# Combine stage of a diffusion trunk: rows scaled by ScalarE and gated by GpSimd, norms and modulations issued one tile later

**Trace summary.** How to read it: one execution, slowest core, us unless ns; L and a number is a source line. 1 busy time by engine, 2 the same in 40 slices (tenths; PEclk the granted TensorE clock), 3 DMA queues, 4 the chain that set the end, 5 groups by cost and what they waited for, 6 DMA issues and landing times. The chain is left out here.

```text
span 2649.6 us, 36219 instructions
## 1 busy us (share of the span) xinstructions
PE 2446.0 (92%) x13882; PEld 1461.9 (55%) x13882; DVE 960.0 (36%) x1848; ACT 583.2 (22%) x1357; POOL 413.0 (16%) x412
## 2 busy tenths in 40 slices
PE   4999989989999999999779999998999999989995
PEld 2445644456557655655445556545655765555552
DVE  1423411373105523622365143127410552352226
ACT  2221200250014103122132212016101410312221
POOL 0004300012000300133410051000300030013333
PEclk7999999999998999999979999999999999989997
DMA  8441036200444131489653110211022413055985
GB/s 323 148 159 57 22 139 221 74 1 32 145 150 124 36 105 37 185 331 405 252 217 113 68 36 33 83 38 35 32 88 80 124 36 105 36 193 210 374 344 213
DMA packets 170685, 357.96 MB, mean 135 GB/s; under 512 B 35652, under 2 KB 57260, under 8 KB 170548
## 3 DMA queue, kind: packets, MB, share of 16 engines
q1 hardware_dynamic: 129812, 267.70, 28.1%
q10 hardware_dynamic: 22176, 46.37, 5.0%
q0 software_dynamic: 18560, 42.01, 4.2%
HBM read 333.70 MB, written 47.48 MB: 144 GB/s over the span
## 5 line engine op out<-in xcount | busy, mean ns | idle before, releaser
L228 PE MATMUL ps<-hT,ring 128*128 128x512 f32 x512 | 231.8, 606 | 6.5 <-PEq L1140 2.7
L237 PE MATMUL ps<-ring,hT 128*128 128x512 f32 x480 | 210.2, 594 | 5.1 <-PEq L1184 4.1
L2499 PE MATMUL ps<-ring,mixT 128*32 128x256 f32 x2688 | 212.5, 379 | 1.5 <-DMA ring<-in_w_e_up 1.1
L1222 POOL TENSOR_TENSOR mix_S<-ring 128x512 f32<-128x512 f32 x16 | 25.3, 1579 | 1084.2 <-POOLq L1359 541.1
L2499 PEld LDWEIGHTS ps<-ring,mixT 128*32 128x32 f32 x2688 | 119.3, 110 | 92.4 <-issue 18.9
L228 PEld LDWEIGHTS ps<-hT,ring 128*128 128x128 f32 x512 | 96.9, 194 | 131.7 <-issue 131.6
L237 PEld LDWEIGHTS ps<-ring,hT 128*128 128x128 f32 x480 | 89.8, 190 | 114.6 <-issue 112.7
L1271 PE MATMUL ps<-late,ring 128*128 128x320 f32 x512 | 145.9, 444 | 7.6 <-PEq L1359 3.9
L2377 PE MATMUL ps<-ring,mixT 128*128 128x512 f32 x320 | 142.5, 605 | 7.6 <-PEq L1184 4.4
L1271 PEld LDWEIGHTS ps<-late,ring 128*128 128x128 f32 x512 | 98.9, 194 | 52.3 <-issue 13.8
L2517 PE MATMUL ps<-ring,ex_hidT 128*32 128x512 f32 x768 | 116.9, 607 | 0.8 <-DMA ring<-in_w_e_down 0.8
(11 more groups left out here) (472 smaller groups left out, 4181.0 us busy)
## 6 DMA issues: line engine op xcount, KB each, us to landing
ring<-in_w_in SPq DMA_DIRECT2D x18, 2048.0 KB, 9.2
ring<-in_w_gate SPq DMA_DIRECT2D x12, 2048.0 KB, 10.1
ring<-in_w_e_down SPq DMA_DIRECT2D x48, 512.0 KB, 15.7
ring<-in_w_e_gate SPq DMA_DIRECT2D x40, 512.0 KB, 7.8
ring<-in_w_e_up SPq DMA_DIRECT2D x40, 512.0 KB, 9.1
co_yg<-y_rows SPq DMA_DIRECT2D x40, 512.0 KB, 5.7
mixT<-in_w_ada ACTq DMA_DIRECT2D x8, 2048.0 KB, 8.6
da_ada_w<-in_w_ada ACTq DMA_DIRECT2D x8, 2048.0 KB, 8.8
```

The costliest lines, as they stand in the source:

```text
L228: pe.matmul(lat, wide[:, k, c], hT[:, k, CTX:TOK], start=(k == 0), stop=(k == kt_n - 1))
L237: last = pe.matmul(out, cx.hT[:, k, tok(t)], wide[:, k, :], start=(k == 0), stop=(k == KT - 1))
L1222: pool.tensor_tensor(s1, a21, a22, ALU.add).then_inc(name("sums"), 1)
L2499: ins = pe.matmul(ps[rows, 2 + b, 0:2 * P].rearrange("p (g f) -> p g f", g=2), xT[:, b, k, rows], ew[:, :, k, :], start=(k == 0), stop=(k ...
```

**Old kernel.**

- time, median of 3 runs: 2659.22 us (2653.51 to 2660.6)
- profiled execution, its own time: 2651.42 us
- its span in the trace: 2649.6 us
- granted TensorE clock, mean: 0.961
- busy: TensorE: 2446.0 us (92%)
- busy: VectorE: 960.0 us (36%)
- busy: ScalarE: 583.2 us (22%)
- busy: GpSimd: 413.0 us (16%)

**Reference program.**

```python
def rmsnorm(x, g):
    xf = x.astype(jnp.float32)
    y = xf * lax.rsqrt(jnp.mean(xf * xf, axis=-1, keepdims=True) + EPS)
    return (y * g.astype(jnp.float32)).astype(x.dtype)
...
    # end of moe_ffn: the weighted sum of four expert rows per token, and the shared expert
    return (routed + shared).reshape(bn, l, d)
...
def trunk_layer(x, cvec, p, layer, ctx=None):
    ...
    h = rmsnorm(x, p["g_pre1"]) * (1.0 + sc1) + sh1        # the next layer begins so
    ...
    x = x + g2 * rmsnorm(moe_ffn(h2, p), p["g_post2"])     # the combine stage ends so
```

**Modification.** In tiles 0 to 3 the one VectorE instruction that scaled and gated a tile becomes two: a ScalarE copy with the inverse norm as its scale, and a GpSimd multiplication with the gate row, ahead of GpSimd's addition. VectorE keeps the reciprocal (`invert`), which now stands inside the `rows` of the next tile, and it keeps scaling, gating and adding for the last tile (`last_rows`). ScalarE scales tile t-1 after it has squared tile t, and squares `x` of a tile one tile later than before. VectorE issues `norm` one tile later, and `modulate_high` also. TensorE's order is unchanged.

```diff
--- before.py
+++ after.py
@@ -2943,20 +2943,28 @@
                 act.activation(fs[:, 4, t:t + 1], fs[:, 3, t:t + 1], ACT.Sqrt, scale=1.0 / D,
                                bias=cx.eps[:, :]).then_inc(sem("n1_rms"), 1)
 
+            def scale_rows(t):
+
+                act.wait_ge(sem("co_inverse"), t + 1)
+                act.activation(acc[:, t, :], acc[:, t, :], ACT.Copy, scale=fs[:, 2, t:t + 1]).then_inc(
+                    sem("co_scaled"), 1)
+
             square_rows(0)
             square_rows(1)
-            square_x(0)
+            scale_rows(0)
             for t in range(2, TILES):
                 square_rows(t)
-                square_x(t - 1)
-                if more:
-                    if t == 2:
+                scale_rows(t - 1)
+                square_x(t - 2)
+                if more and t >= 3:
+                    if t == 3:
                         act.wait_ge(sem("co_mods"), 1)
-                    modulate_low(act, t - 2)
+                    modulate_low(act, t - 3)
+            square_x(LAST - 1)
             square_x(LAST)
             if more:
-                modulate_low(act, LAST - 1)
-                modulate_low(act, LAST)
+                for t in range(LAST - 2, TILES):
+                    modulate_low(act, t)
 
         @block.gpsimd
         def _(pool):
@@ -2966,8 +2974,12 @@
                 pool.tensor_tensor(gpost[:, g, :], gpost[:, g, :], m.gbias, ALU.add).then_inc(sem("co_biased"), 1)
                 pool.wait_ge(sem("co_biased"), g + 1)
                 pool.tensor_tensor(gpost[:, g, :], gpost[:, g, :], m.ggain, ALU.mult).then_inc(sem("co_gate"), 1)
+            pool.wait_ge(sem("co_gate"), 2)
             for t in range(LAST):
                 pool.wait_ge(sem("co_scaled"), t + 1)
+                pool.tensor_tensor(acc[:, t, :], acc[:, t, :], gpost[:, min(t, 1), :], ALU.mult).then_inc(
+                    sem("co_gated"), 1)
+                pool.wait_ge(sem("co_gated"), t + 1)
                 pool.tensor_tensor(x[:, t, :], x[:, t, :], acc[:, t, :], ALU.add).then_inc(sem("x2_ready"), 1)
 
         @block.sync
@@ -3002,10 +3014,17 @@
                 ins = dve.tensor_scalar(diag[:, t, :], cx.ident, m.gates[:, 0, t:t + 1], None, ALU.mult)
             ins.then_inc(sem("co_diag"), 1)
 
+            def invert(t):
+
+                dve.wait_ge(sem("co_rms"), t + 1)
+                dve.reciprocal(fs[:, 2, t:t + 1], fs[:, 1, t:t + 1]).then_inc(sem("co_inverse"), 1)
+
             def rows(t):
 
                 a = acc[:, t, :]
                 for k in range(1, TOP_K):
+                    if t and k == 2:
+                        invert(t - 1)
                     n = t * TOP_K + k
                     dve.wait_ge(sem(f"yg_ready{n % BUFS}"), 16 * (n // BUFS + 1))
                     if k == 1:
@@ -3027,18 +3046,14 @@
                         dve.wait_ge(sem("yg_used"), n + 1)
                 dve.sem_inc(sem("co_done"), 1)
 
-            def scale_rows(t):
-
-                dve.wait_ge(sem("co_rms"), t + 1)
-                step(dve, dve.reciprocal(fs[:, 2, t:t + 1], fs[:, 1, t:t + 1]))
-                if t == 0:
-                    dve.wait_ge(sem("co_gate"), 2)
-                dve.scalar_tensor_tensor(out=acc[:, t, :], in0=acc[:, t, :], scalar=fs[:, 2, t:t + 1],
-                                         in1=gpost[:, min(t, 1), :], op0=ALU.mult, op1=ALU.mult).then_inc(
-                    sem("co_scaled"), 1)
-                if t == LAST:
-                    dve.wait_ge(sem("co_scaled"), t + 1)
-                    dve.tensor_tensor(x[:, t, :], x[:, t, :], acc[:, t, :], ALU.add).then_inc(sem("x2_last"), 1)
+            def last_rows():
+
+                invert(LAST)
+                dve.wait_ge(sem("co_inverse"), TILES)
+                dve.wait_ge(sem("co_gate"), 2)
+                step(dve, dve.scalar_tensor_tensor(out=acc[:, LAST, :], in0=acc[:, LAST, :], scalar=fs[:, 2, LAST:TILES],
+                                                   in1=gpost[:, 1, :], op0=ALU.mult, op1=ALU.mult))
+                dve.tensor_tensor(x[:, LAST, :], x[:, LAST, :], acc[:, LAST, :], ALU.add).then_inc(sem("x2_last"), 1)
 
             def norm(t):
 
@@ -3065,15 +3080,15 @@
                 dve.wait_ge(sem("co_mods_in"), 80)
                 finish_mods(cx, dve, 0, m.mods).then_inc(sem("co_mods"), 1)
                 dve.wait_ge(sem("co_mods"), 1)
-            rows(1)
-            scale_rows(0)
-            for t in range(2, TILES):
+            for t in range(1, TILES):
                 rows(t)
-                scale_rows(t - 1)
-                norm(t - 2)
                 if t >= 3:
-                    modulate_high(t - 3)
-            scale_rows(LAST)
+                    norm(t - 3)
+                if t >= 4:
+                    modulate_high(t - 4)
+            last_rows()
+            norm(LAST - 2)
+            modulate_high(LAST - 3)
             norm(LAST - 1)
             modulate_high(LAST - 2)
             norm(LAST)
```

**After the run.** New time over old: 1.0049, so close to no change.

The changed kernel takes 2669.84 us (median of 8 runs, 2663.23 to 2678.19) against 2656.89 us for the kernel before (8 runs, 2648.05 to 2664.94). The ratio is 1.0049, with a 95% interval of 1.0025 to 1.0073: about 13 us slower. The profiled execution took 2673.75 us.

The account below looks back on a forecast made before the run. VectorE, held up by GpSimd's addition, was taken to pace layer 1, and the turns to set layer 0's end. 9 + 3 = 12 us, less 1, gave 2670 us, 0.4% slower, range 2661 to 2679.

Parts of the forecast that it names:

- its larger term: Layer 0's combine stage: later norms put the first turn behind rows(3) and four turns behind the last rows; 9 us later.
- The first turn moves by some 5.5 us and the last rows by about 5.: Layer 0, TensorE: norm(0) behind rows(3) moves the first turn from 1346.5 to about 1352, the last rows to about 1366.
- Behind the last rows stand a norm, a modulation and four turns in series, and the layer ends 9 us later.: Layer 0's end: 1366 + 2 + 23, and about 2 of waits for GpSimd, is 1393 against 1383.9.
- GpSimd's instruction and VectorE's additions of rows run in turn.: Layer 1: VectorE's two additions took 3.49 us beside GpSimd's 2.34 us instruction, 2.60 without, as if they waited for it.
- So a tile's turn in layer 1 grows by some 1 us, over two tiles.: Layer 1: VectorE loses about 1.3 us per tile, GpSimd gains about 2.34; a turn grows some 1 us, about two tiles.
- The last GpSimd pair starts late because the last tile's square and a copy come first; layer 1 loses about 3 us.: Layer 1's end: GpSimd's last pair waits for the 1.06 us square and a like copy; with the tiles' growth, about 3 us.
- Less 1 us for what VectorE may win in between.: Both combine stages: 1 us taken off the 12 us sum for time VectorE may win in between.

**Why the prediction was right.**

The prediction of 2670 us, slower, was right, and its larger term was right in size and in cause. **The main cause:** in layer 0 the change issues VectorE's norm of tile 0 behind the rows of tile 3, so TensorE's first turn begins 5.0 us later in the stage, the last tile's rows stand behind that turn in TensorE's queue, and VectorE sits 9.8 us for them. With the norms and modulations moved one tile later and nothing else changed, the kernel took 0.44% longer (interval 0.21 to 0.68) and layer 0's combine stage 79.4 us against 67.5 before. With the new split of the work, but each tile scaled right behind its own square and the norms where they stood before, the stage took 66.1 us and the time was that of before (ratio 1.0006, 0.9983 to 1.003). With the whole change, but TensorE's last rows put ahead of the first turn, the stage took 69.8 us in place of 76.7 in one profiled execution.

Point by point:

- *The first turn moves by some 5.5 us and the last rows by about 5.* Measured from the stage's start: 5.0 and 4.3 us. Right.
- *Behind the last rows stand a norm, a modulation and four turns in series, and the layer ends 9 us later.* It ended 9.2 us later: 4.3 for the later last rows, and 4.9 behind them, where it took 28.0 us to the next layer's first matmul (23.1 before). The prediction had about 27 there. Right.
- *GpSimd's instruction and VectorE's additions of rows run in turn.* Right: two additions took 4.78 us beside two GpSimd instructions, 3.49 beside one and 2.60 beside none. The Trainium skill says in "SBUF — State Buffer", section "Who interferes with whom", that a VectorE instruction with two SBUF inputs contends with a GpSimd instruction that reads SBUF, over a shared pair of ports that it calls an exclusive lock. The trace agrees, with these numbers.
- *So a tile's turn in layer 1 grows by some 1 us, over two tiles.* This step failed. A tile's time grew from 6.46 to 6.58 us. VectorE's two additions became 1.3 us longer, and the scaling instruction that it no longer has was 1.3 us long: the one paid for the other.
- *The last GpSimd pair starts late because the last tile's square and a copy come first; layer 1 loses about 3 us.* It lost 4.8 us, and the reason was only half right. With the copy of tile 3 put ahead of the last square, layer 1 stayed at 55.2 us, since GpSimd was still at tile 2. In the changed kernel its four pairs follow each other with gaps of at most half a microsecond, 25.9 us from the first pair's start to the last one's end, so the start of the first pair sets the end. With each tile scaled right behind its own square the first pair started 3.9 us earlier, GpSimd ended 3.3 us earlier, and the stage took 51.9 us. Without the gate multiplication it took 51.0. So what delays layer 1 is the copy that waits for the next tile's square in every tile, together with GpSimd's longer pairs.
- *The term that was left out.* In the changed kernel GpSimd ends after VectorE, and the stores of the last two tiles go together: from the last addition to the end it took 7.3 us, against 5.8 before. That is 1.5 of layer 1's 4.8; the other 3.3 are the later last addition. No run separates the stores from the rest.
- *Less 1 us for what VectorE may win in between.* Nothing of it shows in the two stages.

The stages' sum, 9.2 + 4.8 = 14.0 us, stands against a forecast of 9 + 3 - 1 = 11 and a measured 13. That the forecast time falls on the measured 2669.84 us is in part luck: it counts from 2659.22 us, the median of three runs of the kernel before, where the eight runs it is compared with had 2656.89, and its 3 us for layer 1 rest on a growth of the tiles that did not come.

With later norms and VectorE still scaling, layer 0's stage took 79.4 us, and with the whole change, which adds the split and the later copy, 76.7. So the split gave something back there, less than the later norms cost.

What stays open is how much of layer 0's loss GpSimd's second instruction makes. Without the multiplication the changed kernel's stage was 4.2 us shorter (72.5 us); two diagonals, 0.29 us then and 1.95 and 2.17 us with it, are 3.5 of them. But the kernel before paid as much or more: its diagonals of tiles 0 to 2 took 2.39 to 2.41 us beside GpSimd's one addition.

**What to carry to other kernels.**

Giving an engine's consumer one more tile of slack can delay what stands in order behind that consumer. Before a step is issued later, look on each engine for what stands behind it: here a turn that came 5 us late held rows that TensorE, with the rows put ahead of it, finished 14 us earlier, and the engine that gave the slack then waited 9.8 us for them. Work moved from VectorE to GpSimd frees less of VectorE than its length where the two hold each other up: here 1.3 us came off and the waits took 1.3 us. Price those waits, and follow the receiving engine to its own last instruction, as it may become the one that ends last.

**What the runs showed of the hardware that was not expected.**

Here two busy queues alternated instruction by instruction. With two GpSimd instructions per tile, each of VectorE's two additions ended 1.1 us after the end of a GpSimd instruction, between it and the next one's end, and both sides were recorded as longer: VectorE's additions as 1.50 and 3.25 us (1.3 each without GpSimd), GpSimd's instructions as 2.8 to 3.2 us (2.34 in the kernel before), and VectorE's last residual addition as 3.25 us (1.22 before). VectorE's row instruction that reads one operand from PSUM took 1.28 us in the midst of a GpSimd addition, as it did without one. The Trainium skill says in "SBUF — State Buffer", section "Who interferes with whom", that VectorE instructions with at most one SBUF input, outside its two-port modes, don't contend, which agrees with that 1.28 us. A diagonal of 128x128 took 0.29 us alone and 1.95 to 2.41 us beside a GpSimd addition.
